# Reading sorted expert rows back with 128 partitions, and 64 places for a third expert

### What does this kernel compute?

```python
def moe_swiglu(h, w_router, w_gu, w_down):
    ...
    logits = (ht @ w_router).astype(jnp.float32)
    top_val, top_idx = lax.top_k(logits, TOP_K)          # TOP_K = 2
    top_w = jax.nn.softmax(top_val, axis=-1)
    gates = jnp.sum(jax.nn.one_hot(top_idx, N_EXPERTS, dtype=jnp.float32) * top_w[..., None], axis=1)
    ...
    for e in range(N_EXPERTS):                            # N_EXPERTS = 8
        out = out + gates[:, e:e + 1] * swiglu(ht, w_gu[e], w_down[e])
```

### What does the change do?

Every read-back now takes 128 rows into 128 partitions, beginning at the position's first row; the rows beyond its places belong to the next position, and are not used. The last position's read runs past the sorted rows, so 128 rows behind them are zeroed in layer 0's dense feed-forward part, and the scatter waits for that too. The third position (third-smallest expert) has 64 places instead of 96; the number of small positions, the sorting's capacities, the groups and the rows of `y_rows` that are zeroed follow from `CAPS`.

```diff
-CAPS = (96, 64, 96, 96, 96, 96, 96, 64)
+CAPS = (96, 64, 64, 96, 96, 96, 96, 64)
...
-        picked = a_raw[0:SLOTS, 0:D_MODEL]
+        picked = a_raw[:, 0:D_MODEL]
...
-                n = CAPS[item + 1]
-                sp.dma_start(picked[0:n, :], by_expert(picked_rows)[item + 1][0:n, :]).then_inc(picked_loaded, 16)
+                row = (item + 1) * ROWS
+                sp.dma_start(picked, picked_rows[row:row + P, :]).then_inc(picked_loaded, 16)
...
-            pool.wait_ge(rows_zeroed, 16 * 3)
+            pool.wait_ge(rows_zeroed, 16 * 4)
...
+                        if layer == 0 and s == 6:
+                            act.dma_start(picked_rows[NO_ROW:NO_ROW + P, :], constants[:, C_ZERO:C_END]).then_inc(rows_zeroed, 16)
```

### What does the profiler show before the change?

How to read it: one execution, slowest core, us unless ns; L and a number is a source line. 1 busy time by engine, 2 the same in 40 slices (tenths; PEclk the granted TensorE clock), 3 DMA queues, 4 the chain that set the end, 5 groups by cost and what they waited for, 6 DMA issues and landing times.

```text
span 1510.1 us, 32384 instructions
## 1 busy us (share of the span) xinstructions
PE 1422.0 (94%) x14685; PEld 884.3 (59%) x14685; DVE 483.1 (32%) x702; ACT 346.0 (23%) x504; POOL 102.3 (7%) x128
## 2 busy tenths in 40 slices
PE   5999999999999999799997999999999999999766
PEld 4898889999888988535533235335335335345122
DVE  4875685555568668411000010010010020010021
ACT  4545754333454566200000000000000000000000
POOL 5512000010022000300000000000000000000100
PEclk8999999999999999999999999999999999999999
DMA  9545455655545328799999999999999999999996
GB/s 292 186 156 135 131 195 196 237 187 194 183 152 177 130 93 311 300 353 409 419 387 418 420 383 418 419 387 417 419 383 418 419 388 418 403 389 417 409 418 244
DMA packets 134590, 468.47 MB, mean 310 GB/s; under 512 B 10128, under 2 KB 66480, under 8 KB 105776
## 3 DMA queue, kind: packets, MB, share of 16 engines
q1 hardware_dynamic: 131088, 456.05, 79.0%
q0 software_dynamic: 2176, 6.29, 1.8%
q10 hardware_dynamic: 1184, 4.00, 0.7%
HBM read 460.54 MB, written 9.05 MB: 311 GB/s over the span
## 4 chain that ended last, share of the span: by engine, by line
PE 54%; SPq 27%; DMA 11%; DVE 4%; issue 2%; POOL 1%; ACT 1%; DVEq 0%; ACTq 0%; POOLq 0%
SPq L616 15%; PE bank L1780 12%; PE bank L1474 11%; SPq L621 10%; PE bank L1475 10%; PE bank L1476 10%; PE bank L1802 7%; DMA w_slot<-in_moe_w_gu 7%; DMA w_slot<-in_moe_w_down 2%; SPq L661 2%; DMA w_hi<-in_moe_w_down 1%; DMA w_slot<-in_w_in 1%; PE bank L1510 1%; PE bank L1539 1%; DVE w_slot_lo L515 1%
## 5 line engine op out<-in xcount | busy, mean ns | idle before, releaser
L1780 PE MATMUL bank<-w_slot,a 128*32 128x512 f32 (+1 forms) x4928 | 474.1, 540 | 26.9 <-DMA w_slot<-in_moe_w_gu 25.9
L1780 PEld LDWEIGHTS bank<-w_slot,a 128*32 128x32 f32 x4928 | 159.8, 110 | 335.9 <-issue 262.7
L515 DVE TENSOR_TENSOR w_slot_lo<-w_slot,w_hi_lo 128x2048 fp32r<-128x2048 f32 (+1 forms) x93 | 212.3, 2290 | 111.7 <-ACT w_hi_lo L508 111.0
L508 ACT CAST w_hi_lo<-w_slot 128x2048 fp32r<-128x2048 f32 (+1 forms) x93 | 173.9, 1876 | 131.3 <-PE bank L1476 117.4
L1381 DVE TENSOR_TENSOR a<-a,bank 128x512 f32<-128x512 f32 (+1 forms) x16 | 9.9, 621 | 561.2 <-PE bank L1780 561.2
L1802 PE MATMUL bank<-w_slot,b 128*32 128x256 f32 x2816 | 158.2, 380 | 11.3 <-DMA w_slot<-in_moe_w_down 11.2
L1802 PEld LDWEIGHTS bank<-w_slot,b 128*32 128x32 f32 x2816 | 89.8, 110 | 78.5 <-DMA w_slot<-in_moe_w_down 24.2
L1474 PE MATMUL bank<-w_hi_lo,a_lo 128*128 128x512 f32 x312 | 125.0, 401 | 11.0 <-DVE w_slot_lo L515 5.3
L1474 PE MATMUL bank<-b_lo,w_hi_lo 128*128 128x256 f32 x448 | 127.2, 284 | 0.5 <-DVE b_lo L1075 0.5
L1475 PE MATMUL bank<-b_lo,w_hi_lo 128*128 128x256 f32 x448 | 127.1, 284 | 0.0
L1476 PE MATMUL bank<-b_lo,w_slot_lo 128*128 128x256 f32 x448 | 127.0, 284 | 0.0
(11 more groups left out here) (196 smaller groups left out, 1255.2 us busy)
## 6 DMA issues: line engine op xcount, KB each, us to landing
w_slot<-in_moe_w_gu SPq DMA_DIRECT2D x112, 1024.0 KB, 26.3
w_slot<-in_moe_w_gu SPq DMA_DIRECT2D x112, 768.0 KB, 19.8
w_slot<-in_moe_w_down SPq DMA_DIRECT2D x80, 1024.0 KB, 24.3
w_slot<-in_w_in SPq DMA_DIRECT2D x44, 1024.0 KB, 5.1
w_slot<-in_ffn_w_gu SPq DMA_DIRECT2D x22, 1024.0 KB, 5.1
w_hi<-in_moe_w_gu SPq DMA_DIRECT2D x16, 1024.0 KB, 26.8
w_slot<-in_moe_w_down SPq DMA_DIRECT2D x32, 512.0 KB, 24.2
w_hi<-in_moe_w_down SPq DMA_DIRECT2D x16, 1024.0 KB, 22.2
```

Source lines behind the costliest of these rows:

```text
L508: nc.scalar.copy(hi_slot[n % HI_RING][:, 0:WIDTH[n]], raw[:, 0:WIDTH[n]]).then_inc(hi_ready, 1)
L515: eng.tensor_tensor(lo, raw, hi, ALU.subtract).then_inc(lo_ready, 1)
L1780: last = nc.tensor.matmul(bank[first_bank + b][s * TOKENS:(s + 1) * TOKENS, 0:width], pickedT[:, c, b * TOKENS:(b + 1) * TOKENS], w[:, s * ...
```

### How fast was the old version?

| what | value |
|---|---|
| time, median of 3 runs | 1518.14 us (1510.34, 1518.14, 1519.67) |
| span of the profiled execution (its own time is not listed apart; the run at 1510.34 us is the nearest) | 1510.1 us |
| TensorE busy | 1422.0 us, 94% of the span |
| queue q1, which carries the weights | 456.05 MB, 79.0% of 16 engines' span |
| mean of all transfers | 310 GB/s |

### Faster or slower?

Faster: a run takes 1.0% less time than it did.

The changed kernel takes 1497.13 us (median of 4 runs, 1494.15 to 1498.92); the kernel before, on the same chip, 1515.66 us. The ratio is 0.9895, 95% interval [0.9873, 0.9916]: about 16 us less by the ratio (18.5 us by the medians), where the forecast was 9 us less (1509 against 1518).

A forecast was written before the change was run, and what follows sets the result against it. Transfers were taken to bound the expert stage. Half of the 22 us of dips gone saves 11 us, less 3 us for added bytes, about 8 us net: 1509 us expected, from 1494 to 1523 us.

The forecast's parts named there:

- The limit: Expert stage: transfers bound it, moving about 418 GB/s at a full share, whether TensorE is busy 40 or 28.84 us of 40.
- the share of the dips that goes away: Read-back landings in the expert stage: half of the rate losses goes, 11 us saved, about 8 us net.
- seven dips of 3.2 us: Around each read-back's landing the rate falls to 311, 385 and 290 GB/s, missing 1.34 MB; 22 us over seven experts.
- the other end: Read-backs in the expert stage: if all of the rate losses go, 19 us are saved.
- the added bytes: Read-backs: five grow by 128 KB and two by 256 KB, 1.15 MB, costing 2.8 us at 418 GB/s.
- The smaller third expert: Expert stage: three to two groups saves TensorE about 11 us in every 40, but the transfers end no sooner.
- The slack that it was to give: Expert stage: TensorE's saved time keeps it from becoming the limit if the transfers quicken; no size given.
- The other side: Third-smallest expert over 64 tokens: two overflow rounds, 352 MB each (842 us), end near 3200 us; slower by over 1%: 0.13.
- The zeroing of 128 rows: Written in an earlier stage than the experts, where the transfers have room; no cost was counted.

### Why was the prediction wrong in size?

**The cause of the gain.** It was the read-back into 128 partitions: the dips in the transfers' rate that a read into 96 or 64 partitions makes went away. With this part alone the kernel took 1497.1 us against 1512.0 (ratio 0.9907, interval 0.9886 to 0.9928); both parts together gave 0.9895 (0.9873 to 0.9916). One more read of 384 KB per expert into 96 partitions, put into the changed kernel, made it about 23 us slower, while the same 384 KB of the same rows read into 128 partitions made it 6.0 us slower, about the price of its bytes (6.6 us at 418 GB/s).

**The limit was named rightly.** Transfers set the pace of the expert stage: their rate is about 418 GB/s at a full share before and after, and the time went as the dips in that rate went. Around each read-back of 96 or 64 rows the rate had fallen, to 290 GB/s over 5 us in one case; with 128 partitions the same place shows 413 to 420 GB/s.

**The step that failed was the share of the dips that goes away.** The prediction counted seven dips of 3.2 us, 22 us, and took half of them (11 us) as gone; it left the other half to the row stores that come before the read, and named all of them gone (22 us, less 3 us for the added bytes) as the other end. No row of the trace before split a dip between the read and the stores, so the half was a guess. The runs show that all of it was the read: in the changed kernel and with the read-back alone no dip at a read-back is left between 745 us and the last one, although the row stores are. The whole was sized too high as well, which by luck made the miss smaller. There were six dips and not seven: around the first read-back the transfers run at some 300 to 400 GB/s before and after alike, and the second read-back follows the first by 101.6 us in both. And the one dip that was measured, 3.2 us, was on the high side: the five-microsecond rows of the six read-backs between 760 and 1345 us lack 1,443 GB/s in all against 418, which over 5 us is 7.2 MB, or 2.9 us each and 17.3 us together. Less 2.8 us for the added bytes (1,152 KB) that is 14.5 us. In the traces 14.4 us are gone between the first read-back and the last packet of the weights; the run with the read-back alone gained 14.9 us by its medians.

**What a read into fewer partitions cost was not its own time.** 384 KB take 0.94 us at 418 GB/s. But in the kernel before, between 773 and 777 us, while the packets of one read-back were being served, its 4 KB packets took 266 to 372 ns (means of 1 us each) instead of 161, and the weights' 6 KB packets 403 to 435 ns instead of 237. The queue was full of weights, and they were slowed for some 8 us; the DMA share stayed at 1.02 to 1.03, so a busy share alone doesn't tell such a stretch from a good one.

**The smaller third expert was judged rightly as to the end, with a small remainder.** The prediction said that TensorE's savings end nothing sooner. With the 64 places alone the ratio is 0.9973 (0.9956 to 0.9990), 4 us; the profiled execution shows only 0.9 us of it between the first read-back and the last packet of the weights, so where the rest of it lies stays open. On top of the wider read its effect was not resolved (0.9895 against 0.9907, with overlapping intervals).

**The slack that it was to give was hardly needed.** The prediction said that the smaller expert keeps TensorE from becoming the limit if the transfers quicken. With the wider read alone, TensorE was busy for 380.00 of 380 us between 960 and 1340 us, and started an expert's down-projection every 109.4 us there, against 111 to 112 us in the kernel before; in the changed kernel, too, three experts in a row (down-projections from 1005.9 to 1334.0 us) took 109.4 us each. So TensorE ran at its own pace there in both. But with the wider read alone the transfers kept 417 GB/s, running further ahead of it in the ring of 16 slots (541.7 us from the second to the seventh read-back, against 545.7 us between the same experts' down-projections), and the last expert, with two groups, takes TensorE less time than its weights take to come: from the first to the seventh read-back it took 643.3 us, with the smaller third expert as well 643.5 us. Transfers and TensorE are close to balance there now; what a further gain of the transfers alone would bring was not measured.

**The other side did not come.** The prediction's strongest way to a slower kernel was a third-smallest expert with over 64 tokens, which would start the two overflow rounds and end near 3200 us. For this input they did not run: in the profiled execution the queue moved 457.10 MB, 1.05 MB more than before, and no second pass over 352 MB of weights. The zeroing of 128 rows, which the prediction took as free, shows no price: the first read-back starts between 653.3 and 658.2 us in the four kernels with it, and at 655.7 and 657.9 us in the two without.

**Why fewer partitions slow every packet** was not measured directly here. The Trainium skill, page "SBUF — State Buffer", section "Door 1: The DMA port swizzle", states that partitions 0 to 63 reach only 8 of the 16 ports through which transfers enter, and its page "DMA: Bandwidth & Descriptors", section "The descriptor swizzle", that in a 128-partition transfer each engine writes a port of its own. That engines therefore share ports in a read into 64 or 96 partitions is an inference and was not shown. The traces agree so far as the packets do take nearly twice as long (425 against 237 ns at 776 us, with 96 partitions; 431 ns at 1333 us, with 64); no row here names a port.

### What carries over to other kernels?

Where a queue of weights runs at full rate, look at the rate in stretches of a few microseconds: here a dip at a full DMA share meant that packets were slow, and a small transfer into fewer partitions beside them was the cause. Price such a transfer by what the whole queue loses around it, not by its own bytes; here rounding the rows up to 128 partitions added bytes for 2.8 us and took away dips of 17.3 us. Work taken from TensorE, which a ring of 16 slots decouples from the transfers here, moved the end by about 4 us (ratio 0.9973).

### What was not expected of the hardware?

- A read of 256 KB into 64 partitions and one of 384 KB into 96 cost the queue about the same: the dips of the six read-backs lack 224 to 268 GB/s (summed over their 5 us rows), that of the only 64-partition one among them 225.
- 4 KB packets into 128 partitions did not slow anything: in the changed kernel they took about 161 ns among 6 KB packets at 237 ns, the same as elsewhere. So it wasn't the packets' size.
- One short stretch with a lower rate stayed in the changed kernel, near the last read-back: 335 GB/s at a share of 0.85 between 1290 and 1295 us. The share fell with the rate there, which it does not in a dip at a read-back, so it is another kind; the kernel before has a weaker one near its last read-back (353 GB/s at 0.99 between 1310 and 1315 us). The queue that issues the transfers shows no wait there, so the cause stays open.
